# Order of the cached and the new products in the sampled attention, and the sampled state update in two products of 32 rows

**Trace summary.** One profiled execution on the slowest core, in us unless ns is written; L12 is line 12 of the kernel. 1 busy time (PEld: TensorE's weight loads), 2 busy tenths in 40 slices (PEclk: granted clock), 3 DMA queues, 4 the chain that ended last, 5 costly groups with the idle time before them and its releaser, 6 DMA issues. The chain is left out here.

```text
span 2138.8 us, 42546 instructions
## 1 busy us (share of the span) xinstructions
PE 2046.0 (96%) x16255; PEld 1974.6 (92%) x16255; DVE 1200.3 (56%) x2198; ACT 737.0 (34%) x1236; POOL 709.1 (33%) x642
## 2 busy tenths in 40 slices
PE   4999999999999999999999989999999789999996
PEld 4999999999999888889899989999999789999996
DVE  6456555555553334662522259999998964562223
ACT  4322222222222113552322235555555533342220
POOL 3023212312321222000311137888888831021210
PEclk9999999999999999999999999999999999999998
DMA  5211121111122234211233323333333222223332
GB/s 174 95 51 61 54 70 51 61 62 56 55 68 78 82 130 142 69 50 61 94 131 123 123 73 89 89 90 90 88 90 87 78 68 80 83 69 124 114 106 94
DMA packets 74931, 184.59 MB, mean 86 GB/s; under 512 B 26360, under 2 KB 26680, under 8 KB 74536
## 3 DMA queue, kind: packets, MB, share of 16 engines
q1 hardware_dynamic: 66672, 163.58, 24.5%
q0 software_dynamic: 3504, 9.63, 1.4%
q10 hardware_dynamic: 4608, 9.44, 1.2%
HBM read 163.56 MB, written 19.06 MB: 85 GB/s over the span
## 5 line engine op out<-in xcount | busy, mean ns | idle before, releaser
L541 PE MATMUL acc<-act_hi,w_hi 128*128 128x288 f32 x4128 | 921.3, 305 | 26.5 <-DVE w_lo L1407 21.1
L541 PE MATMUL acc<-act_hi,w_lo 128*128 128x288 f32 x4128 | 890.1, 297 | 0.0
L541 PE MATMUL acc<-act_lo,w_hi 128*128 128x288 f32 x4128 | 889.2, 297 | 0.0
L541 PEld LDWEIGHTS acc<-act_hi,w_hi 128*128 128x128 f32 x4128 | 666.4, 191 | 49.4 <-DVE w_lo L1407 23.0
L541 PEld LDWEIGHTS acc<-act_lo,w_hi 128*128 128x128 f32 x4128 | 670.4, 190 | 0.0
L541 PEld LDWEIGHTS acc<-act_hi,w_lo 128*128 128x128 f32 x4128 | 670.4, 190 | 0.0
L2032 POOL TENSOR_TENSOR arena<-arena 128x512 f32<-128x512 f32 (+1 forms) x266 | 400.2, 1505 | 318.8 <-ACT arena L1272 283.8
L987 ACT ACTIVATE w_hi<-w_raw 128x1024 fp32r<-128x1024 f32 x266 | 277.6, 1053 | 396.1 <-DMA w_raw<-wt 201.0
L1407 DVE TENSOR_TENSOR w_lo<-w_raw,w_hi 128x1024 fp32r<-128x1024 f32 x266 | 364.7, 1393 | 37.8 <-ACT w_hi L987 36.9
L1410 DVE SCALAR_TENSOR_TENSOR gp<-arena,par,gp 128x64 f32<-128x64 f32 (+1 forms) x688 | 247.9, 441 | 0.0
L987 ACT ACTIVATE arena<-arena,par 128x512 f32<-128x512 f32 x240 | 166.6, 720 | 166.2 <-POOL arena L2032 107.4
(11 more groups left out here) (253 smaller groups left out, 1583.1 us busy)
## 6 DMA issues: line engine op xcount, KB each, us to landing
w_raw<-wt SPq DMA_DIRECT2D x266, 512.0 KB, 3.7
full<-x SPq DMA_DIRECT2D x8, 576.0 KB, 8.8
arena<-x SPq DMA_DIRECT2D x16, 288.0 KB, 3.3
x_scratch<-full ACTq DMA_DIRECT2D x16, 288.0 KB, 3.9
arena<-x_scratch SPq DMA_DIRECT2D x16, 288.0 KB, 2.8
out_y<-full ACTq DMA_DIRECT2D x16, 288.0 KB, 2.4
arena<-state_in SPq DMA_DIRECT2D x6, 512.0 KB, 3.9
out_sdn<-arena POOLq DMA_DIRECT2D x6, 512.0 KB, 3.2
```

The costliest lines, as they stand in the source:

```text
L541: ins = pe.matmul(acc[:, s, i, 0:HALF], w[:, s, wk], a[:, k, i * HALF:(i + 1) * HALF], start=(k == 0 and j == 0), stop=(k == KT - 1 and j ...
```

**Starting point.**

| what | value |
|---|---|
| median of 3 runs | 2141.63 us (2139.81 to 2143.63) |
| profiled execution | 2140.49 us, span 2138.8 us |
| TensorE matmul busy | 2046.0 us (96%) |
| TensorE weight load busy | 1974.6 us (92%) |
| VectorE busy | 1200.3 us (56%) |
| ScalarE busy | 737.0 us (34%) |
| GpSimd busy | 709.1 us (33%) |
| mean granted TensorE clock | 0.978 of full speed |

**Computes.**

```python
# attention: the new tokens look at 128 cached keys and at the new keys themselves
kk = jnp.concatenate([k_buf, k], axis=1)
vv = jnp.concatenate([v_buf, v], axis=1)
o = sink_attention(q, kk, vv, window_mask(qpos, kpos), sinks)
# in sink_attention
p = e / (jnp.sum(e, axis=-1, keepdims=True) + jnp.exp(sk - m))
return jnp.einsum('...hgqk,...khd->...qhgd', p, v)

# gated delta rule: one chunk of 8 tokens for each sampled sequence, 8 heads of 128 x 128 state
v_new = u_i - jnp.einsum('nhck,nhkv->nhcv', w_i, s)
s = s * gl_i[..., None, None] + jnp.einsum('nhck,nhcv->nhkv', kg_i, v_new)
```

**Change tried.** The sampled attention issues all products of the cached values of a step first, then all of the new ones. Of each PSUM half (64 partitions, one for each `q`) the first product has the start flag and the last the stop flag. The sampled state update keeps two products of 512 columns for each head, but the first takes rows 0 to 31 (sequences 0 to 3) and the second rows 32 to 63 (sequences 4 to 7), each against the same 512 columns of `vpx`, which is 64 x 512 instead of 64 x 1024, under a new mask with four columns.

```diff
--- before.py
+++ after.py
@@ -53,7 +53,8 @@
 C_ONES, C_NEGS = C_TRIS + 64, C_TRIS + 128
 C_SEQ = C_NEGS + 64
 C_WIN = C_SEQ + NB
-N_CONST = C_WIN + W + NT
+C_SEQ4 = C_WIN + W + NT
+N_CONST = C_SEQ4 + NB // 2
 
 
 P_G0, P_G1, P_GF = 0, 16, 32
@@ -386,7 +387,7 @@
 
         s0 = [a.rearrange("p (b d) -> p b d", b=NB) for a in
               (fa[:, 2304:3328], arena[:, 7424:8448], arena[:, 2304:3328], arena[:, 3328:4352])]
-        vpx = arena[0:NS, 4352:5376].rearrange("p (b d) -> p b d", b=NB)
+        vpx = arena[0:NS, 4352:4864].rearrange("p (b d) -> p b d", b=NB // 2)
         osq_s = arena[0:NS, 10364:11388].rearrange("p (h d) -> p h d", h=H)
         ksqs = arena[:, 11388:11644].rearrange("p (i s t) -> p i s t", i=2, s=2)
         rs_ = arena[0:NS, 11644:11900].rearrange("p (i d) -> p i d", i=2)
@@ -814,7 +815,8 @@
                     if h % 2:
                         pe.wait_ge(samp_dve, SD[f"S{h - 1}"])
                     for i in range(2):
-                        ins = pe.matmul(gp[:, i, :], kg_s[:, h, :], vpx[:, 4 * i:4 * i + 4, :], start=True, stop=True)
+                        rows = slice(32 * i, 32 * i + 32)
+                        ins = pe.matmul(gp[:, i, :], kg_s[rows, h, :], vpx[rows, :, :], start=True, stop=True)
                 elif name == "o_chan":
                     pe.wait_ge(samp_dve, SD["on"])
                     for h in range(H):
@@ -902,14 +904,17 @@
                     r = int(name[5])
                     pe.wait_ge(sa_act, SAA[f"v_new{r}"])
                     pe.wait_ge(vc_in, 16)
+                    out = lambda b, q: (gp[64 * q:64 * q + 64, 2, 0:256]
+                                        .rearrange("p (j b t) -> p b j t", j=4, b=NB)[:, b])
+                    cols = lambda q: slice(32 * (2 * r + q), 32 * (2 * r + q) + 32)
                     for b in range(NB):
                         for q in range(2):
-                            g = 2 * r + q
-                            o_ = gp[64 * q:64 * q + 64, 2, 0:256].rearrange("p (j b t) -> p b j t", j=4, b=NB)[:, b]
-                            pe.matmul(o_, vc[:, b, 64 * g:64 * g + 64], probT_s[:, b, 32 * g:32 * g + 32],
-                                      start=True, stop=False)
-                            ins = pe.matmul(o_, v_new[0:NT, b, 64 * q:64 * q + 64],
-                                            probT_n[0:NT, b, 32 * g:32 * g + 32], start=False, stop=True)
+                            pe.matmul(out(b, q), vc[:, b, 64 * (2 * r + q):64 * (2 * r + q) + 64], probT_s[:, b, cols(q)],
+                                      start=(b == 0), stop=False)
+                    for b in range(NB):
+                        for q in range(2):
+                            ins = pe.matmul(out(b, q), v_new[0:NT, b, 64 * q:64 * q + 64], probT_n[0:NT, b, cols(q)],
+                                            start=False, stop=(b == NB - 1))
                 ins.then_inc(sa_pe, 1)
 
             def attention_unit(u, phase):
@@ -2178,7 +2183,8 @@
                     pool.wait_ge(samp_dve, SD[f"vp{h // 2}"])
                     if h:
                         pool.wait_ge(samp_pe, SPE[f"ns{h - 1}"])
-                    ins = tt(vpx, vps[:, h % 2, :].unsqueeze(1).to_broadcast([NS, NB, P]), per_row(cst[0:NS, C_SEQ:C_SEQ + NB], P))
+                    ins = tt(vpx, vps[:, h % 2, :].unsqueeze(1).to_broadcast([NS, NB // 2, P]),
+                             per_row(cst[0:NS, C_SEQ4:C_SEQ4 + NB // 2], P))
                 elif name == "f1":
                     pool.wait_ge(samp_act, SA["osq"])
                     ins = tt(fa_s, sos, kq(nrm_s, 1))
@@ -2333,9 +2339,10 @@
     c[:NS, C_ONES:C_ONES + NS] = same
     c[:NS, C_NEGS:C_NEGS + NS] = np.where(same & (j <= i), 0, NEG)
     c[:NS, C_SEQ:C_SEQ + NB] = j // NT == np.arange(NB)[None, :]
+    c[:NS, C_SEQ4:C_SEQ4 + NB // 2] = j // NT % (NB // 2) == np.arange(NB // 2)[None, :]
     t = np.arange(P)[:, None] % NT
     c[:, C_WIN:C_WIN + W] = np.where(np.arange(W)[None, :] >= t, 0, NEG)
-    c[:, C_WIN + W:] = np.where(np.arange(NT)[None, :] <= t, 0, NEG)
+    c[:, C_WIN + W:C_WIN + W + NT] = np.where(np.arange(NT)[None, :] <= t, 0, NEG)
     return c
 
 
```

**Predicted.** The prediction took TensorE to bound the kernel. It summed 12 us from the sampled attention's two steps and 3.5 us from the state update's eight heads to about 15.5 us less, 2126 us, with a range of 2119 to 2138 us.

**Effect.** New time over old: 0.9872, so faster.

The changed kernel takes 2113.75 us (median of 4 runs, 2109.88 to 2117.43) against 2141.77 us before: a ratio of 0.9872, 95% interval 0.985 to 0.9894, so 28 us less. In a second series it took 2116.71 us against 2139.58 us, ratio 0.9886 (0.986 to 0.9913), 23 us less.

The account below looks back on a forecast made before the run.

Parts of the forecast that it names:

- TensorE sets the pace here, and what its small steps save reaches the end: Whole kernel: small steps stand in line with the projections, so TensorE time saved moves the end nearly one for one.
- Alternating 128-row and 8-row weights keep the next weights from loading early: Sampled attention: changing row size blocks early weight loads; grouped, this happens once in a step of 64 short matmuls.
- The size of the attention's gain: Sampled attention, two steps: each costs 5.5 instead of 11.5 us, so 12 us saved for both.
- 0.057 us a matmul: Grouped attention step: half of 0.114 us, since weights have half of 128 columns; 3.7 us for a step.
- The clock falls at the end of each grouped step: Sampled attention: clock probably still falls at the grouped step's end, costing 1.8 us; if it never falls, 2122 us.
- What the attention cost before: Sampled attention before the change: 9.3 us in the step plus some 2.2 us lost behind it, 11.5 us a step.
- The state update's gain: State update: only the first product's second matmul and the second's first overlap; 0.46 us a head, 3.5 us for eight.
- The sum: Both changed places together: about 15.5 us less, 2126 us.
- The rival: Short matmuls: 0.115 us is a floor whatever the order; only the update's 3.5 us or less remain; no change, chance 0.15.

**Why the time went further down than forecast.**

The forecast was 2126 us (range 2119 to 2138), 15.5 us less; the kernel went from 2141.77 to 2113.75 us, 28 us less, and by 23 us in a second series. The direction and both places of the gain were right; both were sized too small. The main cause of the gain is that 128-row and 8-row weights no longer alternate in the sampled attention: with its order alone changed, the kernel took 2123.86 instead of 2140.37 us, 16.5 us less. Full clock is TensorE's upper level, 2.4 GHz, and half clock 1.2 GHz.

- **TensorE sets the pace here, and what its small steps save reaches the end.** Right. With only the attention's order changed, 17.2 us went from its stretch and 16.5 us from the time.
- **Alternating 128-row and 8-row weights keep the next weights from loading early.** That the alternation costs is shown, and it is the main cause. With the order left as it was and the 8-row product replaced by a second 128-row one, a step of 64 matmuls took 2.0 us instead of 9.3. At full clock a product of two matmuls advanced by 0.23 us with the change of rows and advances by 0.066 us without, so one change cost 0.16 us. Of the 7.2 us between the two steps, some 5 us are the 31 changes inside a step, and 1.9 us is half clock (the last 16 products took 0.35 us each instead of 0.23). The weight loads fit the step too: with the change of rows the next load began only with its own matmul, both at 989.41 us, and without it 0.03 us ahead. Whether the load alone is held back, or everything in the array has to finish first, these rows don't tell apart. The Trainium skill, TensorEngine Tiling (Array Packing), Key Properties, says that changing the tiling mode, not just the tile, drains TensorE. The two orders fit that, with 0.16 us for each change; that 8 rows against 128 count as another mode is argued from this fit and not shown apart.
- **The size of the attention's gain: 12 us forecast, 17.2 us measured. This is the step that failed.** The forecast took 0.057 us a matmul, from short matmuls on weights of 128 columns, halved for 64 columns. That is what they take in a row on one half of the array's columns: with the halves one after the other they took 0.056 us each and a step 3.57 us. In the change, products for the two key-value heads of a step use different column halves and alternate, and these overlap: 0.033 us each, 2.10 us a step. The trace of before had a hint that wasn't used: in the prompt attention four matmuls of 256 columns that alternate the halves took 0.59 us, while four of 512 columns that all used the full width took 1.91 us, more than three times as much for twice the columns.
- **The clock falls at the end of each grouped step, 1.8 us.** Wrong for the change, right for the slower variant. With 2.1 us a step the clock stayed at full (granted clock 1.00 over the whole stretch), in both steps of all four profiles in which a step took 2.0 or 2.1 us; with 3.57 us a step it fell to half behind each of the two, and 3.0 us were lost for both. So the missed overlap cost the forecast twice, by the slower variant: 2.9 us directly, and 3.0 us through the clock. Had the forecast left the fall out and kept its 0.057 us, it would have said 2122 us, still above what was measured.
- **What the attention cost before: 11.5 us a step.** Right for the first step, too much for the second, which took 8.3 us and lost about 1.8 us behind it. Both together cost 21.4 us and not 23, and now they cost 4.2 us and not 11. So 1.6 us too much before hid a part of the 6.8 us too much after.
- **The state update's gain: 3.5 us forecast, 6.8 us measured in its steps.** That the two products overlap was right, the size off. The forecast let only one of four matmuls overlap with another, since it held that they start in order, 0.46 us saved a head (eight of which make 3.7 us and not 3.5). A step fell from 1.91 to 1.06 us, by 0.85 us. The trace has the four matmuls start in two pairs, 6 and 7 ns apart within a pair, where before they followed each other after 0.43 to 0.53 us. So both pairs overlap entirely. With both products on the same 32 rows a step took 1.90 us, so it is the two row groups that do it and not the smaller number of rows. The Trainium skill, TensorE: Matmul & The Clock Gate, Why this matters for your kernels, says that matmuls of few rows run concurrently when each lies in a row group of its own, and that a single one of 32 rows takes as long as one of 128. The 1.06 us agree with the first; with the second agrees that 32 rows took 1.90 us and 64 rows 1.91, while no run here has this product with 128 rows.
- **What of the 6.8 us reaches the end.** With the state update alone changed, 5.7 us in one series and 4.5 in the other, but unsteadily: its runs go from 2123 to 2142 us. The stretch around the update took 86.3 us in one profile of that kernel, 92.5 and 97.3 us in two profiles of the changed kernel and 96.3 us before it, at granted clocks of 0.98, 0.91, 0.86 and 0.95. Length times granted clock, an estimate of the work at full clock, gives 84.6, 84.2 and 83.7 us with the new update and 91.5 us before: some 7 us less each time, as the steps say, and the rest is the clock. The unchanged short matmuls between the heads are followed by half clock in some of these and not in others. That the clock makes the whole spread of the runs is supported by the list of runs alone: the longer ones have a mean granted clock lower by about 0.006, which over 2130 us is 13 us, and they take 12 us more. What decides whether it falls in a given run stays open.
- **The sum.** Attention 16.5 us and state update 5.7 us, each alone, make 22 us; the change brought 28 us in the first series and 23 us in the second. The second agrees with the two parts. In the first profile 4.8 us came from one output section in which the same projections ran at 205.1 instead of 209.9 us, at the same granted clock of 0.99. It was not seen in the second profile of the changed kernel, nor with either part alone, so it belongs to the run and not to the change. Its cause was not found, and whether the other runs of the first series had it is not known. With its two terms at their measured size, 17.2 and 6.8 us, the forecast's sum would have been 2117.6 us: so its range was missed by the terms, and only a few us of the first series are left without an account.
- **The rival, a floor of 0.115 us for any short matmul whatever the order**, which would have left the time at 2138.5 us, is refuted by the 0.033 us. The 0.114 us of those short matmuls, on which it and the forecast's 0.057 us rested, was read a little too slow: 3.64 us for 32 of them is a length that reaches past the next start, and from start to start it is 3.49 us, 0.109 us each.

**What to carry to other kernels.**

Group small matmuls by the number of rows of their weights, even where the operands belong together and would be issued in pairs: each change between 128 and 8 rows cost 0.16 us here, five times as much as the matmul itself at 0.033 us. Within a group, let neighbours alternate between the column halves of the array, and give independent small products different row groups. (The two products here also wrote different PSUM banks, before and after; whether that is needed was not tried.) Count what a run of short matmuls does to the clock with its length: the same 64 matmuls cost nothing behind them at 2.1 us, and 1.5 us at 3.6 us. And take more than one profile before a stretch is compared: without any change in its code one section moved by 4.8 us from run to run.

**What the runs showed of the hardware.**

- Two column halves with weights of all 128 rows overlap when they alternate: 33 ns a matmul of 32 columns, against 56 ns on one half at a time. With weights of 8 rows it is the same (32 matmuls in 1.05 us, against 1.80).
- Two 32-row products of 512 columns on different row groups take 1.06 us, on the same rows 1.90 us, and as 64-row products 1.91 us.
- The same code ran at a different clock from run to run: the stretch ahead of all changed code took 727.5 us in one profile of the changed kernel and 722.6 us in the other, at granted clocks of 0.99 and 1.00.
- The same projections took 205.1 us in one profile of the changed kernel and 209.9 us in the other, at a granted clock of 0.99 in both. The cause is open.
